# Sliding-window attention units taken two at a time on TensorE, and the step-size projection in two matmul passes

## The edit

The attention's order of steps is made in pairs: both units' transposes, then the scores of the units three ahead of each, then both values products. For the step sizes the weight block holds the 32 columns twice; the low part is written over the second copy of the high part, so that one 64-column operand holds high and low side by side. It is multiplied by the data's high and low part (16 matmuls in place of 24), and the two halves of the result are added after the transposes.

```diff
-    for i, u in enumerate(units):
+    for i in range(0, n if x == "a" else 0, 2):
+        out += [("aT", *units[i]), ("aT", *units[i + 1])]
+        for j in (i, i + 1):
+            if j + 2 < n:
+                out.append(("aE", *units[j + 2]))
+            if j + 3 < n:
+                out.append(("aS", *units[j + 3]))
+            if j == i and i and units[i - 1] in closing:
+                out.append(("aO", *units[i - 1]))
+            if j + 2 < n:
+                out.append(("aR", *units[j + 2]))
+        if i and units[i - 1] in closing:
+            out.append(("aP", *units[i - 1]))
+        out += [("aV", *units[i]), ("aV", *units[i + 1])]
+    for i, u in enumerate(units if x == "n" else []):
...
-        dtf = ar(24, SEQ)[0:HEADS]
+        dtf = ar(24, SEQ)[0:HD]
...
+                        if b == ("dt",):
+                            part = wsh[n % NSET][:, :].rearrange("p (k c) -> p k c", k=KD)[:, :, HEADS:HD]
+                            low(part, src.rearrange("p (k c) -> p k c", k=KD)[:, :, HEADS:HD], part)\
+                                .then_inc(*done("split", ("split", L), ("slot_free", L)))
+                            continue
...
+            def doubled(job, name, src):
+
+                b = open_bank(job)
+                w, _ = weights(name)
+                for kt in range(KD):
+                    for j in range(2):
+                        last = mm(b[0:HD, :], w[:, kt * P:kt * P + HD], src[j][:, kt, :], start=kt + j == 0, stop=kt == KD - 1 and j == 1)
+                last.then_inc(*used(name, ("mm", *job)))
...
-                        last = nc.tensor.transpose(b[:, t * HEADS:(t + 1) * HEADS], dtf[:, tok(t)], ident[0:HEADS, 0:HEADS])
+                        last = nc.tensor.transpose(b[:, t * HD:(t + 1) * HD], dtf[:, tok(t)], ident[0:HD, 0:HD])
...
-                if k == "L" and a in RAW:
+                if k == "L" and a == ("dtl",):
+                    doubled(a, ("dt",), xg)
+                elif k == "L" and a in RAW:
...
-                    b = ps(("dt",))[:, 0:P].rearrange("p (a b) -> p a b", a=NT)
-                    link(nc.vector.tensor_tensor(dtmp, b, over(rowb[:, R_DTB:R_DTB + HEADS], NT, 1), ALU.add))
+                    b = ps(("dt",))[:, 0:2 * P].rearrange("p (a b) -> p a b", a=NT)
+                    link(nc.vector.tensor_tensor(dtmp, b[:, :, 0:HEADS], over(rowb[:, R_DTB:R_DTB + HEADS], NT, 1), ALU.add))
+                    link(nc.vector.tensor_tensor(dtmp, b[:, :, HEADS:HD], dtmp, ALU.add))
...
-            w = np.concatenate([f["ssm_in_w"][0][:, -HEADS:], np.zeros((D, P - HEADS), np.float32)], 1)
+            w = np.concatenate([f["ssm_in_w"][0][:, -HEADS:]] * 2 + [np.zeros((D, P - HD), np.float32)], 1)
```

More of the change, by code:

```diff
@@ L955, in _ @@
                     act.wait_ge(*at("raw_scaled", "dtl"))
-                    nc.scalar.activation(dtf, ps(step)[0:HEADS, :], ACT.Copy).then_inc(*done("dtf", ("dtf",), ("free", "dtl")))
+                    nc.scalar.activation(dtf, ps(step)[0:HD, :], ACT.Copy).then_inc(*done("dtf", ("dtf",), ("free", "dtl")))
                 if k == "dt":
@@ L1830, in _ @@
                     dve.wait_ge(*at("mm", *step))
-                    nc.vector.tensor_tensor(ps(step)[:, :], ps(step)[:, :], rtb0, ALU.mult)\
+                    rows = HD if step == ("dtl",) else P
+                    nc.vector.tensor_tensor(ps(step)[0:rows, :], ps(step)[0:rows, :], rtb0[0:rows], ALU.mult)\
                         .then_inc(*done("raw_scaled", ("raw_scaled", *step)))
```

## The computation

```python
u = rms_norm(h, norm_w)
zxbcdt = u @ in_w
z, xbc, dt = jnp.split(zxbcdt, [D_INNER, D_INNER + CONV_CH], axis=-1)
...
dt = jax.nn.softplus(dt.astype(jnp.float32) + dt_bias.astype(jnp.float32))
...
scores = jnp.einsum('bnqhgd,bnkhd->bnhgqk', qb, kk).astype(jnp.float32) * (HEAD_DIM ** -0.5)
...
scores = jnp.where(valid[None, :, None, None], scores, -jnp.inf)
...
m = jnp.maximum(jnp.max(scores, axis=-1, keepdims=True), sink)
e = jnp.exp(scores - m)
probs = e / (jnp.sum(e, axis=-1, keepdims=True) + jnp.exp(sink - m))
out = jnp.einsum('bnhgqk,bnkhd->bnqhgd', probs.astype(v.dtype), vv)
```

## The kernel as it stood

| what | us |
|---|---|
| time, median of 3 runs (1401.39 to 1403.73) | 1403.54 |
| the profiled execution's own time | 1402.74 |
| its span | 1400.9 |
| TensorE busy in the span | 1364.5 (97%) |
| VectorE busy | 824.8 (59%) |
| ScalarE busy | 683.6 (49%) |
| GpSimd busy | 529.2 (38%) |
| first attention, first transposes (L1587) to last values product | 590.7 to 660.6 |
| TensorE waiting in 588 to 662 for ScalarE's copies (L1117) | 2.5 |
| TensorE waiting there for GpSimd's scaling (L760) | 1.2 |
| TensorE waiting there for VectorE (L2167) | 0.2 |
| ScalarE's exponentials of one full unit (L1107), 612.56 to 614.53 | 2.0 |

### Profiler output for the unedited kernel

The page is one execution under the profiler, slowest core; times in us unless marked ns, Lnnn a source line. Parts: engine busy times, 40 slices in busy tenths (PEclk is TensorE's granted clock), DMA queues, the critical chain, the costliest instruction groups (busy, mean ns, idle before and its releaser), DMA issues.

```text
span 1400.9 us, 17933 instructions
## 1 busy us (share of the span) xinstructions
PE 1364.5 (97%) x6664; PEld 1075.1 (77%) x6664; DVE 824.8 (59%) x1435; ACT 683.6 (49%) x1146; POOL 529.2 (38%) x259
## 2 busy tenths in 40 slices
PE   8999999999999999999999999999999999999998
PEld 6877777777778878767888887766677788888887
DVE  5576464757567744785677323467745654544665
ACT  6654635636366443684555312344645423232563
POOL 3553554635320034466000344134452655555200
PEclk9999999999999999999999999989999999999999
DMA  5222222212232232211333342130013233333331
GB/s 189 91 75 61 90 62 83 84 61 75 75 92 91 90 91 91 61 46 53 99 90 122 104 135 76 51 101 16 16 31 91 91 96 100 92 104 91 111 100 61
DMA packets 33078, 116.81 MB, mean 83 GB/s; under 512 B 3932, under 2 KB 4316, under 8 KB 32736
## 3 DMA queue, kind: packets, MB, share of 16 engines
q1 hardware_dynamic: 31976, 111.85, 25.8%
q10 hardware_dynamic: 1016, 3.81, 0.8%
HBM read 113.55 MB, written 2.10 MB: 83 GB/s over the span
## 4 chain that ended last, share of the span: by engine, by line
PE 88%; DVE 4%; ACT 3%; issue 2%; POOL 1%; DMA 1%; ACTq 0%; DVEq 0%
PE bank L1289 85%; PE bank L1744 1%; PE bank L1587 1%; ACT wsh L850 1%; DMA h<-in_xT 1%; POOL arena L760 0%; PE bank L1463 0%; POOL wsl L702 0%; DVE arena L1985 0%; ACT arena L1225 0%; PE bank L1498 0%; DVE arena L2271 0%; DVE arena L1905 0%; DVE arena L2185 0%; PE bank L1742 0%
## 5 line engine op out<-in xcount | busy, mean ns | idle before, releaser
L702 POOL TENSOR_TENSOR wsl<-ring,wsh 128x1024 fp32r<-128x1024 f32 x144 | 351.6, 2442 | 565.1 <-ACT wsh L850 565.0
L850 ACT ACTIVATE wsh<-ring 128x1024 fp32r<-128x1024 f32 x199 | 210.6, 1058 | 460.6 <-PE bank L1289 437.5
L1289 PE MATMUL bank<-parts1h,wsh 128*128 128x512 f32 (+1 forms) x736 | 293.5, 399 | 10.3 <-POOL wsl L702 3.4
L1289 PE MATMUL bank<-parts1h,wsl 128*128 128x512 f32 (+1 forms) x736 | 286.5, 389 | 0.0
L1289 PE MATMUL bank<-parts1l,wsh 128*128 128x512 f32 (+1 forms) x736 | 286.4, 389 | 0.0
L1289 PE MATMUL bank<-parts0h,wsh 128*128 128x512 f32 x704 | 281.2, 399 | 3.6 <-issue 1.3
L1289 PE MATMUL bank<-parts0h,wsl 128*128 128x512 f32 x704 | 274.5, 390 | 0.0
L1289 PE MATMUL bank<-parts0l,wsh 128*128 128x512 f32 x704 | 274.2, 390 | 0.0
L1289 PEld LDWEIGHTS bank<-parts1h,wsh 128*128 128x128 f32 x736 | 139.0, 189 | 47.9 <-issue 7.1
L1289 PEld LDWEIGHTS bank<-parts0h,wsh 128*128 128x128 f32 x704 | 132.1, 188 | 40.5 <-issue 8.6
L1289 PEld LDWEIGHTS bank<-parts1h,wsl 128*128 128x128 f32 x736 | 139.0, 189 | 29.2
(11 more groups left out here) (319 smaller groups left out, 1806.7 us busy)
## 6 DMA issues: line engine op xcount, KB each, us to landing
ring<-in_wstream SPq DMA_DIRECT2D x206, 512.0 KB, 3.6
arena<-in_alibi ACTq DMA_DIRECT2D x2, 1024.0 KB, 5.2
outT<-arena SPq DMA_DIRECT2D x8, 256.0 KB, 2.6
h<-in_xT SPq DMA_DIRECT2D x2, 256.0 KB, 5.7
h<-in_xT ACTq DMA_DIRECT2D x2, 256.0 KB, 6.4
h<-in_xT SPq DMA_DIRECT2D x1, 512.0 KB, 8.3
h<-in_xT ACTq DMA_DIRECT2D x1, 512.0 KB, 9.2
arena<-in_cmpb ACTq DMA_DIRECT2D x1, 496.0 KB
```

The source lines that it names most:

```text
L702: return nc.gpsimd.tensor_tensor(dst, src, hi.bitcast(F32), ALU.subtract)
L850: nc.scalar.activation(wsh[n % NSET][:, :], src, ACT.Copy).then_inc(*done("high", ("high", L)))
L1289: return nc.tensor.matmul(*args, **kw)
```

## On the chip

The kernel now needs 0.90% more time.

| | before | after |
|---|---|---|
| time, median of 4 runs each, us | 1403.63 (1401.39 to 1404.27) | 1416.25 (1413.74 to 1416.84) |
| ratio to before, 95% interval | | 1.0090 [1.0077, 1.0104] |
| span of the profiled execution, us | 1400.9 | 1413.9 |
| mean granted clock of TensorE in the span | 0.993 | 0.988 |
| TensorE busy, us | 1364.5 | 1366.2 |

The kernel became 12.6 us slower. Of the 13.0 us between the two spans, 2.4 had gathered before the attention began (593.09 against 590.67) and 11.2 came inside it; 0.6 was given back behind it. Of the 2.4 us, 0.8 were there at 59 us, behind the step sizes (the same six 128x128 matmuls start at 58.51 before and at 59.31 after).

The account below looks back on a forecast made before the run. TensorE was taken to bound the kernel. Attention: about 11 us of new waits, less 2.8 for fewer changes and about 2.5 of old waits, given as +5.5; step sizes 0; forecast 1408.8 us, range 1402.5 to 1412.5.

Parts of the forecast that it names:

- a loop from one odd unit's transposes to the next: Attention: chain through VectorE, ScalarE and GpSimd of about 9.3 us, against about 5.7 us of TensorE's work without filling.
- the attention's sum, "+5.5 us": Attention: new waits of about 11 us, less 2.8 for fewer changes and about 2.5 of old waits.
- 11 less 2.5: Attention: about 11 us of new TensorE waits, less about 2.5 us of old waits that vanish.
- the fewer changes of kind of matmul: Attention: some 14 fewer changes between kinds of matmul, at about 0.2 us each, save 2.8 us.
- The saving itself: Attention: batching like matmuls saves changes of kind, some 14 at about 0.2 us, -2.8 us.
- the 0 us: Step sizes: 8 of 24 matmuls saved only lengthen the fifth projection's wait for its GpSimd split; 0 us.
- The forecast's rival: Attention: loop closes within TensorE's work, savings of 2.8 and 1.6 us stand, 1399 us; chance of faster 0.14.

Follow-up runs that it names:

- the fifth: Against the step sizes' part alone: 13 dummy matmuls of 512 columns in the wait of the fifth early projection; 1402.65 us against 1403.06 before.
- the first four experiments: Step sizes' part alone 1404.57 us; attention in pairs alone 1413.23; those pairs with dummy matmuls in waits 1410.00; pairs with scores moved back up 1402.92; before 1402.88.

## Review

### Why the prediction was wrong

The main cause of the measured 12.6 us: in the paired order the scores of every second unit are computed one group of transposes later and its own transposes come sooner. The chain scores, mask, exponentials, reciprocal, scaling then no longer fits behind TensorE's work. TensorE waits 11.0 us in front of transposes (10.7 of them for GpSimd's scaling; all its waits there were 3.9 us before), and behind the longest of these waits, in two places, its clock falls to half. With the paired order alone the kernel took 1413.23 us against 1402.88; with only the second transposes of each pair moved back behind the first scores it took 1402.92.

- **The direction and the mechanism of the attention's waits were right.** The forecast named a loop from one odd unit's transposes to the next of about 9.3 us against 5.7 us of TensorE's work, and waits in the second to fourth pairs, at the narrow units and behind them. The trace has 9.5 us (615.33 to 624.87) and seven waits of 1.1 to 2.6 us in these places.
- **The failed step is the closing of the attention's sum, "+5.5 us": it priced the waits at full clock and left out that a waiting TensorE also gets slower.** In the trace after, the granted clock is near 0.5 from about 603 to 610 and from 624 to 630 us, and eight transposes take 1.97 in place of 1.09 us. With dummy matmuls in the waits the clock stayed at 1.00 and the paired attention, from its first transposes to its last values product, took 76.94 in place of 80.16 us. So the clock costs about 3.2 us there. The medians of the whole kernel, 1410.00 and 1413.23 us, say the same, but their four runs each overlap. The slow stretches cost more than 3.2 us of work (twice 15 us at a mean clock of 0.77 lack 6.9 us); a part of it stands in the shadow of the same chain, as the waits are 11.0 us with the slow stretches and, with the dummies in them counted, 13.7 us without.
- **Two terms of that sum were also off in size.** In the kernel with dummies the waits and the dummies that stand in them are 3.6 + 10.1 = 13.7 us, 9.8 more than the 3.9 before; the forecast had 11 less 2.5, so 8.5. Most of that lies in the second pair, 3.4 us where the forecast had 2. And the fewer changes of kind of matmul saved about 1.8 us and not 2.8: the attention in that kernel lasts 76.94, less 13.7 is 63.2, against 68.92 less 3.9 is 65.0 before. 9.8 less 1.8 is the 8.0 us by which that attention is longer than the one before; with the clock's 3.2 it is the 11.2 us of the whole change.
- **That the trace after shows 11.0 us of waits, as forecast, is luck.** The forecast meant waits at full clock, and those are 13.7 us; the slow matmuls filled the difference. The forecast's own sum, 11 less 2.8 and 2.5, is also 5.7 and not 5.5, which changes nothing.
- **The saving itself is real but small.** Two groups of transposes in a row take 1.90 us to the next start where each took 1.03 before a group of scores. The Trainium skill, page "TensorEngine Tiling (Array Packing)", section "Key Properties", says that a change of the tiling mode drains TensorE; the rows agree as far as eight transposes ahead of 64-row scores take 1.03 us and ahead of a full-array layer 0.85. The saving is not free if the order has to be loosened for it.
- **The step sizes: the wait was foreseen, the fall of the clock behind it was not.** The forecast was that the eight saved matmuls only lengthen a wait for GpSimd's split weights, at 0 us. The wait did grow, from 0.23 to 3.18 us, and the projection behind it starts at 35.13 us against 35.17. But 1.3 us later matmuls start 0.42 instead of 0.23 us apart. That part alone took 1404.57 us against 1402.88 (interval of the ratio 1.0000 to 1.0019), and 1402.65 against 1403.06 with the wait filled by dummies. In the profiles, counted from the same earlier instruction, the place behind the step sizes is reached 1.9 us later than before with the wait empty, and as soon as before with it filled. So by these profiles the 0 us would have held at full clock.
- **The forecast's rival** (masks and exponentials overlap well enough that the loop closes within TensorE's work, 1399 us) is refuted by the paired order alone, which took 1413.23 us against 1402.88.

The two parts measured alone add up to the whole within their intervals: 10.4 + 1.7 = 12.1 of 12.6 us.

### What to carry to other kernels

Grouping like instructions on an in-order engine shortens the distance between producer and consumer for every second item; write down, for each item, the work that stands between its first and its next instruction on that engine, and compare it with the latency of the chain through the other engines, before counting what fewer changes save. A wait that grows to 2 or 3 us on TensorE can cost more than its own length, as it did here behind the pairs and behind the step sizes; price the slower matmuls behind it as well. If the wait can't be removed, dummy matmuls in it can be worth their place: they shortened the paired attention from 80.16 to 76.94 us. Matmuls taken away ahead of a wait that ends at a fixed time bring nothing, and here probably less than nothing.

### What the runs showed of the hardware

Where the clock of TensorE falls is not tied to the end of the wait: in the kernel after, the wait of 3.18 us ended at 35.13 us and the first slow matmuls are those of 36.2 to 36.4, 1.3 us later. With the step sizes' part alone the wait had the same length (3.17 us) and the very first matmul was slow (0.79 in place of 0.50 us). The clock is full again in both from 41 us on (1.00 in the stretch of 41 to 44 us).

The same wait can cost or not. At 84 us TensorE waits 2.48 us for ScalarE in the kernel before and in the one after, where everything comes 0.8 us later. TensorE's windows of before and then of after:

```profile
84.00:86.00 2.00, 0.09 (x1) 1.00 0.00 0
86.00:88.00 2.00, 2.00 (x14) 1.00 0.00 0
88.00:90.00 2.00, 2.00 (x10) 1.00 0.86 242
```

```profile
84.00:86.00 2.00, 0.23 (x2) 1.00 0.05 18
86.00:88.00 2.00, 1.29 (x7) 0.89 0.00 0
88.00:90.00 2.00, 2.00 (x8) 0.50 0.55 96
```

The wait is 2.5 us in all five experiments too; the fall is in the profiles of four of them (0.97 as mean of 50 to 100 us) and not in the fifth, that with the step sizes' wait filled. Its price is the same each time, 1.6 us: from the start of the transposes behind the wait to that of a later group (L1498 before) it takes 29.8 us in the two profiles without the fall (85.91 to 115.69 before) and 31.4 us in the five with it (86.71 to 118.09 after). It is there also in the kernel with the second transposes moved back, which was no slower than before by its median. So single spans differ by it. These are profiles of different kernels, one of each; that executions of one kernel differ too shows in the mean clocks of the 19 timed beside the first four experiments, all of the kernel before: 0.990 to 0.996, with 1405.25 us at the lowest clock and 1400.73 at 0.995. The Trainium skill, page "TensorE: Matmul & The Clock Gate", section "Part 1: The HAM clock gate", says that the gate has only two settings, that it follows how busy TensorE has recently been, and that at a kernel's start the moment of the change differs from run to run of the same kernel. The rows agree: 0.50 and 1.00 are the only levels in stretches without a change, and equal waits in the middle of a program met with different answers from profile to profile.

VectorE's small operations can last until GpSimd's running instruction ends. The one at 621.36 us in the kernel after (128x4 values) takes 1.01 us, to 622.37, where it takes 0.16 at 619.13; GpSimd's scaling beside it ends at 622.34. All eleven such operations of VectorE of over 0.4 us between 592 and 650 us, in the kernels before and after, end 0.01 to 0.03 us behind an instruction of GpSimd, while the masks beside the same scaling keep their 0.28 us. GpSimd then waited 0.58 us for the odd unit's reciprocal, so this may be a part of the loop's length. No run here takes the neighbour away, so that it is the cause is not shown.
